# Attention masks moved to VectorE, latent heads reordered, four fixed places for split weights, four pairs for turned probabilities

## The chip, the cores and the metric

One core of a Trainium2 chip runs the whole program in one launch. The metric is the time of one execution on the device in microseconds (us); lower is better. Engines are named as in the profile: PE is TensorE, DVE VectorE, ACT ScalarE, POOL GpSimd, SP SyncE. Each works through its own instructions in order and waits for others by semaphores.

## The reference, cut to what matters

512 tokens of width 1024 go through two blocks in fp32. The first has a recurrent branch and a sliding-window attention side by side, an MLP and a gated embedding. The second has two layers: AB (eight dilated-mixture heads and eight latent heads) and C (eight differential heads), each followed by a layer norm, a convolutional FFN, another layer norm and a gated embedding.

```python
# window attention (16 heads, blocks of 128 queries, 256 keys)
s = jnp.where(valid, s, -jnp.inf)
m = jnp.maximum(jnp.max(s, axis=-1, keepdims=True), sink)
e = jnp.exp(s - m)
probs = e / (jnp.sum(e, axis=-1, keepdims=True) + jnp.exp(sink - m))
# latent heads of AB
cq = rms_norm(h[..., o3:o4], q_norm, RMS_EPS)
qb = (cq @ w_q_up).reshape(B, S, B_HEADS, B_NOPE + B_ROPE)
q_pe = apply_rope(qb[..., B_NOPE:], cos_b, sin_b, B_ROPE)
kv = (ckv @ w_kv_up).reshape(B, S, B_HEADS, B_NOPE + B_V)
out_b = dense_attention(qb, kb, vb, (B_NOPE + B_ROPE) ** -0.5)
```

The dilated mixture is three windowed softmaxes joined by their log-sum-exps. In both kernels it is one softmax over all 512 keys with one additive mask, whose entries hold the logarithm of how many patterns see a pair, or a very negative number.

## The kernel before, in words

**Products.** Every fp32 operand is split into a rounded part `hi` and a rest `lo`, and a product is three matmuls into one PSUM bank: hi x hi, lo x hi, hi x lo (L1226, L1227, L1228). The 2872 weight tiles come in 359 chunks of eight. A chunk is loaded by SP (512 KB, L1985), rounded by ACT (`w_hi`, L1401; in a few stretches by DVE, L1590), and its rest is made by POOL (`w_lo`, L1915). Split chunks stand in places of 128x1024: three fixed ones (`SPLIT_SLOTS`), and two more that lie in `mask_hi` and `mask_lo` (`EXTRA_A`, `EXTRA_B`; in the trace such chunks are named mask_hi and mask_lo). `slot_on` and `slot_off` switch the two on and off in the plan: four places up to the end of window attention, five in the rest of block one, three from the first embedding of the second block through the mixture heads, four in the latent heads, five from the product `ab_w_out` through the FFN, four in the next embedding and layer C, five again to the end.

**Order.** `make_plan` (L279) writes one list of steps, and each engine's program walks it and issues its part of every step. `weave` (L258) mixes generators into the list by the share of each that is done: for every head slot the products of one head, the softmax of a head before it and the value products of a third run interleaved. POOL and ACT put the roundings of a new chunk between their other work as soon as the plan says a place is free.

**Window attention** (`window_softmax`, `window_values`). For two heads and 128 queries, `scores1` is three matmuls of 256 keys for each head (L1304 to L1306) and a fourth, identity times band mask (L1307), 64 in all. DVE takes the negative maximum of both heads (L1664), ACT the exponentials with their sums from the bank (L1456).

**Softmax of AB and C** (`softmax_map`, `times_values`). A unit is a head. For each of four query tiles: `scores`, in the mixture heads with two more matmuls, identity times `mask_hi` and `mask_lo` (L1334, L1335, 32 of each); DVE negative maximum (L1780); ACT exponential with its sum (L1523); DVE reciprocal (L1786) and scaling (L1789). When all four are scaled, PE turns one 128-column block of each into a bank (`turn`, L1232, out of t_tiles), ACT rounds it (pt_hi, L1426), DVE takes the rest (pt_lo, L1609), and PE multiplies by the values (`pv`). Turned probabilities have two pairs in the mixture heads (`pt`) and three in latent and C heads (`ptx`, which is mask_hi and mask_lo). With three pairs the order is turn 0, 1, 2, pv 0, turn 3, pv 1, and so on.

**Latent heads** (`qkv_latent`). For each: product q_up; DVE multiplies it by rstd (L1809, 128x512) and its rotary rows by the sine (L1811, 32x512); POOL multiplies by the cosine (L1969) and adds (L1971); ACT splits lat_q (L1426, 96x512). Then product kv_up, DVE L1814, split lat_k (64x512). `head_values` turns the values (L1232 out of m_tiles), once for a head.

**Layer norm.** DVE adds the product to x (L1763), POOL sums the eight tiles of x (`x_sum`, L1975), PE reduces the sum over the partitions (L1374).

## Time and profile before

| | |
|---|---|
| runs | 2626.74, 2630.08, 2632.47 us, median 2630.08 us |
| profiled execution | 2629.4 us, its span 2628.1 us |
| PE busy | 2458.3 us, 94% of the span |
| chain of waits | PE 71%, DVE 11%, ACT 8%, POOL 6% |
| weights moved | 359 loads of 512 KB |

The span runs from the first to the last instruction of the profiled execution; 1.3 us lie around it. A busy matmul of 512 columns shows as some 0.39 us, yet the next starts 0.23 us behind it at full clock: they overlap, and the distance between starts is what one costs. [...]

### The profile page before, as it was taken

What the parts mean: (1) busy time and instruction counts of PE and PEld (TensorE: products, weight loads), DVE (VectorE), ACT (ScalarE), POOL (GpSimd) and SP (SyncE); (2) the same over time, 40 slices, a digit from 0 to 9 for tenths busy, and PEclk for the clock granted to TensorE, in tenths of its full rate; (3) what the DMA queues carried; (4) which work ended last, traced back from release to release, by engine and by line L of the source; (5) the groups of instructions that cost most, each with busy time, mean ns of one, the idle gap of its engine ahead of it and who ended that gap; (6) DMA issues with size and microseconds to landing.
All of it is one profiled execution on the core that took longest, in us unless ns stands there. A gap on an engine that the chain in (4) does not pass through costs nothing.

```text
span 2628.1 us, 28273 instructions
## 1 busy us (share of the span) xinstructions
PE 2458.3 (94%) x10820; PEld 1957.3 (74%) x10820; DVE 1112.4 (42%) x1795; ACT 1066.9 (41%) x1705; POOL 1138.3 (43%) x570
## 2 busy tenths in 40 slices
PE   5989998999999998998778999999899998999999
PEld 4667776877888876676566888888667776888887
DVE  4656467331222134554563413125477744312134
ACT  3453347533223334344442523234455644423233
POOL 5322455564444445333434444444544424444452
PEclk8999998999999999998888999999999998999999
DMA  3101222322223222111002233322211112323331
GB/s 130 41 25 49 81 80 72 102 96 86 94 92 112 97 87 65 41 48 38 32 17 72 81 104 98 98 96 65 90 57 57 50 55 66 103 96 97 99 96 62
DMA packets 57013, 198.95 MB, mean 76 GB/s; under 512 B 6448, under 2 KB 6832, under 8 KB 56880
## 3 DMA queue, kind: packets, MB, share of 16 engines
q1 hardware_dynamic: 55584, 194.87, 23.2%
q10 hardware_dynamic: 1296, 2.27, 0.2%
q8 instruction: 87, 1.43, 0.2%
q14 instruction: 46, 0.38, 0.0%
HBM read 195.02 MB, written 2.10 MB: 75 GB/s over the span
## 4 chain that ended last, share of the span: by engine, by line
PE 71%; DVE 11%; ACT 8%; POOL 6%; issue 3%; DMA 1%; DVEq 0%; POOLq 0%; ACTq 0%; SPq 0%
PE bank L1226 21%; PE bank L1227 21%; PE bank L1228 21%; PE bank L1232 2%; POOL w_lo L1915 1%; DVE t_tiles L1774 1%; POOL t_tiles L1975 1%; DVE stats_sb L1780 1%; ACT w_hi L1401 1%; ACT t_tiles L1523 1%; DVE pt_lo L1609 1%; PE bank L1369 1%; DMA m_tiles<-in_p 1%; PE bank L1279 1%; ACT qk_hi L1426 1%
## 5 line engine op out<-in xcount | busy, mean ns | idle before, releaser
L1915 POOL TENSOR_TENSOR w_lo<-w_raw,w_hi 128x1024 fp32r<-128x1024 f32 x238 | 572.6, 2407 | 775.5 <-ACT w_hi L1401 747.7
L1915 POOL TENSOR_TENSOR mask_lo<-w_raw,mask_hi 128x1024 fp32r<-128x1024 f32 x121 | 292.8, 2421 | 325.6 <-ACT mask_hi L1401 314.7
L1226 PE MATMUL bank<-a_hi,w_hi 128*128 128x512 f32 x996 | 403.7, 405 | 19.3 <-POOL a_lo L1942 13.8
L1228 PE MATMUL bank<-a_hi,w_lo 128*128 128x512 f32 x996 | 394.4, 396 | 0.0
L1227 PE MATMUL bank<-a_lo,w_hi 128*128 128x512 f32 x996 | 394.2, 396 | 0.0
L1226 PE MATMUL bank<-h_hi,w_hi 128*128 128x512 f32 x864 | 348.0, 403 | 10.3 <-issue 5.1
L1227 PE MATMUL bank<-h_lo,w_hi 128*128 128x512 f32 x864 | 338.8, 392 | 0.0
L1228 PE MATMUL bank<-h_hi,w_lo 128*128 128x512 f32 x864 | 338.6, 392 | 0.0
L1401 ACT ACTIVATE w_hi<-w_raw 128x1024 fp32r<-128x1024 f32 x226 | 237.1, 1051 | 219.6 <-PE bank L1228 182.3
L1226 PEld LDWEIGHTS bank<-a_hi,w_hi 128*128 128x128 f32 x996 | 191.3, 192 | 62.4 <-issue 23.2
L1228 PEld LDWEIGHTS bank<-a_hi,w_lo 128*128 128x128 f32 x996 | 190.7, 191 | 41.8
L1227 PEld LDWEIGHTS bank<-a_lo,w_hi 128*128 128x128 f32 x996 | 191.5, 192 | 38.6 <-issue 1.2
L1763 DVE SCALAR_TENSOR_TENSOR x_resid<-x_resid,bank 128x512 f32<-128x512 f32 x104 | 71.0, 684 | 329.1 <-PE bank L1228 329.1
L1226 PE MATMUL bank<-a_hi,mask_hi 128*128 128x512 f32 x516 | 205.3, 398 | 0.7 <-DVE a_lo L1841 0.7
L1226 PEld LDWEIGHTS bank<-h_hi,w_hi 128*128 128x128 f32 x864 | 163.9, 190 | 56.0 <-issue 22.9
L1228 PE MATMUL bank<-a_hi,mask_lo 128*128 128x512 f32 x516 | 202.4, 392 | 0.0
L1227 PE MATMUL bank<-a_lo,mask_hi 128*128 128x512 f32 x516 | 202.3, 392 | 0.0
L1227 PEld LDWEIGHTS bank<-h_lo,w_hi 128*128 128x128 f32 x864 | 164.0, 190 | 35.4 <-issue 2.9
L1228 PEld LDWEIGHTS bank<-h_hi,w_lo 128*128 128x128 f32 x864 | 163.6, 189 | 34.8
L1226 PE MATMUL bank<-h_hi,mask_hi 128*128 128x512 f32 x432 | 171.1, 396 | 4.5 <-DVE h_lo L1609 3.4
L1228 PE MATMUL bank<-h_hi,mask_lo 128*128 128x512 f32 x432 | 168.7, 390 | 0.0
L1227 PE MATMUL bank<-h_lo,mask_hi 128*128 128x512 f32 x432 | 168.7, 390 | 0.0
(314 smaller groups left out, 3926.4 us busy)
## 6 DMA issues: line engine op xcount, KB each, us to landing
w_raw<-in_weights SPq DMA_DIRECT2D x359, 512.0 KB, 3.5
x_resid<-in_x ACTq DMA_DIRECT2D x8, 256.0 KB, 9.5
out<-x_resid SPq DMA_DIRECT2D x8, 256.0 KB, 2.1
...
```

The lines of the kernel that those rows point to most:

```text
L1226: pe.matmul(out, w_parts[0], x_parts[0], start=start, stop=False)
L1227: pe.matmul(out, w_parts[0], x_parts[1], start=False, stop=False)
L1228: return pe.matmul(out, w_parts[1], x_parts[0], start=False, stop=stop)
L1232: done = pe.transpose(out[:, i * P:(i + 1) * P], tile, ident)
L1279: done = pe.matmul(bank[:, tt * s.n:(tt + 1) * s.n], ap(part)[:, tt * P:(tt + 1) * P], cols, start=i == 0, stop=i == len(s.buf) - 1)
L1369: done = pe.matmul(var[:, at + tt:at + tt + 1], tile[:, tt * P:(tt + 1) * P], ones[:, 0:1], start=start and tt == 0, stop=stop and tt == 3)
L1401: act.activation(hi, raw[:, x % RAW_SLOTS, :], ACT.Copy).then_inc(*up("w_rounded_act", "w_hi", x))
L1426: act.activation(pair(s.buf)[0][rows], ap(s.tmp)[rows], ACT.Copy).then_inc(*up("act_rounded", "hi", op, i))
L1523: act.activation(ap(s.buf), bank, ACT.Exp, bias=st[:, 0:1], accum_out=st[:, 1:2]).then_inc(*up("act_value", "exp", *s.key))
L1609: dve.tensor_tensor(lo[rows], ap(s.tmp)[rows], f32(hi[rows]), ALU.subtract).then_inc(*up("dve_rest", "lo", op, i))
L1763: dve.scalar_tensor_tensor(x_sb[:, n, :], x_sb[:, n, :], s.arg, bank, ALU.mult, ALU.add).then_inc(*up("dve_value", "x", stage, n))
L1915: pool.tensor_tensor(lo, raw[:, x % RAW_SLOTS, :], f32(hi), ALU.subtract).then_inc(*signal("w_rest", "w_lo", x))
```

## The change: masks, places, pairs and the latent heads

What it does:

1. **Masks.** The matmuls L1307, L1334 and L1335 go. `mask` is one plain fp32 buffer of 128x896, into which SP loads the band and later a staircase of the mixture mask, two loads in place of four. DVE adds the mask and takes the maximum in one operation (`tensor_tensor_reduce`: bank plus mask, times -1, running minimum) that writes the masked negative scores to SBUF: one for each head in window attention (64), one for each query tile in the mixture heads (32). It stands for two instructions, the pass and a 128x1 read of the accumulator. The exponential reads SBUF in place with scale -1, and the bank is free when DVE has passed. The step `masks`, in which ACT and POOL split the mask (L1519, L1964, four each), goes.
2. **Places.** `w_hi` and `w_lo` have four fixed places from start to end. The two extra ones and their switching go.
3. **Pairs.** Turned probabilities have four pairs (three `pt` and one tile of `h` or `a`). `times_values` issues the four turns, then the four value products, and `weave` is told 8 steps from 0.05 on instead of 5 from 0.12 (12 for 8 in the last slot; in layer C 9 for 6 and 14 for 11).
4. **Latent heads.** A new step `root_table` multiplies cosine and sine into rstd once (two DVE operations of 32x512). Per head the DVE multiplication by it is followed by one DVE addition of 32x512; the sine product and both POOL operations go. Split lat_q moves behind kv_up and split lat_k.

The diff, cut to its core:

```diff
-RAW_SLOTS, SPLIT_SLOTS = 3, 3
-EXTRA_A, EXTRA_B = SPLIT_SLOTS, SPLIT_SLOTS + 1
+RAW_SLOTS, SPLIT_SLOTS = 3, 4
...
-    pt = [("pt", i) for i in range(2)]
+    pt = [("pt", i) for i in range(3)]
...
-            before = p.this_bank(b, ("exp1", g, i, jj))
+            before = p.this_bank(b, ("nmax1", g, i, jj, 1))
...
-    slots_freed = slot_off(EXTRA_A) + slot_off(EXTRA_B)
-    for qt in range(4):
-        p.add("load_mask", qt, n=qt, buf=t[2 + qt], before=p.take(t[2 + qt], ("mask_hi", qt), ("mask_lo", qt)))
+    p.add("load_mask", before=(("nmax1", 1, 7, 1, 1),))
     embed(0, "ple", h, "ab", a, (("tile", "ab_latent", 5),), True)
-    p.add("masks", buf=tuple(t[2:6]), before=slots_freed)
...
-            before = p.this_bank(b, ("exp", unit, qt))
+            before = p.this_bank(b, ("masked" if mask else "exp", unit, qt))
...
-        behind, moved = len(room) - 1, []
-        for ct in range(4 + behind):
+        moved = []
+        for ct in range(8):
             if ct < 4:
...
-                dst = p.next_of(f"pt{len(room)}", room)
+                dst = room[ct]
...
-            if ct >= behind:
-                c = ct - behind
+            else:
+                c = ct - 4
...
+        p.add("root_table", before=(("rstd", "q_lat"), ("kpe_rot",)))
...
-        p.add("q_up", hh, n=hh, bank=got[0], buf=m[0], tmp=m[1],
-              before=p.take(m[0], ("hi", "lat_q", hh), ("lo", "lat_q", hh)), before_tmp=p.take(m[1], ("q_rot", hh)))
-        p.split("lat_q", hh, q_dst, m[0], (("q_rot", hh),), free, rows=slice(0, B_DIM))
+        p.add("q_up", hh, n=hh, bank=got[0], buf=m[hh % 2], before=p.take(m[hh % 2], ("hi", "lat_q", hh), ("lo", "lat_q", hh)))
...
             p.add("copy_kpe", hh, n=hh, buf=k_dst, before=k_free)
+        p.split("lat_q", hh, q_dst, m[hh % 2], (("q_rot", hh),), free, rows=slice(0, B_DIM))
...
-        weave((part, steps), (softmax, 4), (values, 8 if slot == n_ab + 2 else 5, 0.12))
+        weave((part, steps), (softmax, 4), (values, 12 if slot == n_ab + 2 else 8, 0.05))
...
-    slot_on(EXTRA_B, ("pv", 15, 3))
...
-                    pe.matmul(out, q_lo[rows, cols], k_hi[rows, keys], start=False, stop=False)
-                    done = pe.matmul(out, ident_r[:, :], band_r[:, 2 * P - width:2 * P], start=False, stop=True)
+                    done = pe.matmul(out, q_lo[rows, cols], k_hi[rows, keys], start=False, stop=True)
...
-                if mask:
-                    q.wait_ge(("mask_hi", 3), ("mask_lo", 3))
-                    pe.matmul(bank, ident_r[:, :], mask_hi[:, qt, :], start=False, stop=False)
-                    done = pe.matmul(bank, ident_r[:, :], mask_lo[:, qt, :], start=False, stop=True)
...
+            elif s.kind == "scores" and s.arg[3]:
+                at = 3 * P - s.n * P
+                q.wait_ge(("scores", *s.key), ("load", "mask", 1), *s.before)
+                dve.tensor_tensor_reduce(ap(s.buf), bank, mask[:, at:at + S], -1.0, NO_MAXIMUM, ALU.add, ALU.min, stat(s.i)[:, 0:1]
+                                         ).then_inc(*up("dve_value", "masked", *s.key))
...
-                q.wait_ge(("q_up_in", hh), ("sin", "b"), *s.before_tmp)
-                dve.tensor_tensor(ap(s.tmp)[PE_ROWS], ap(s.buf)[ROT_ROWS], sin_t[ROT_ROWS], ALU.mult).then_inc(*up("dve_value", "q_sin", hh))
+                q.wait_ge(("q_up_in", hh))
+                dve.tensor_tensor(ap(s.buf)[PE_ROWS], ap(s.buf)[PE_ROWS], ap(s.buf)[ROT_ROWS], ALU.add).then_inc(*up("dve_value", "q_rot", hh))
...
-                pool.tensor_tensor(raw_q, raw_q, cos_t[PE_ROWS], ALU.mult).then_inc(*signal("pool_value", "q_cos", hh))
-                q.wait_ge(("q_cos", hh), ("q_sin", hh))
-                pool.tensor_tensor(raw_q, raw_q, ap(s.tmp)[PE_ROWS], ALU.add).then_inc(*signal("pool_value", "q_rot", hh))
```

**How it moves instructions.** The first place is on PE in the mixture heads, between the fourth scores of head 4 and the first turn of its probabilities (t_tiles). Before, the fourth scores are followed by a value product and three weight products, of which the last is shown, then the value turn of another head and the first scores of head 5:

```order
L1226 MATMUL bank<-a_hi,w_hi 128x512
L1227 MATMUL bank<-a_lo,w_hi 128x512
L1228 MATMUL bank<-a_hi,w_lo 128x512
L1232 MATMUL bank<-mats,m_tiles 128x128 x4
L1226 MATMUL bank<-qk_hi 128x512
L1227 MATMUL bank<-qk_lo,qk_hi 128x512
L1228 MATMUL bank<-qk_hi,qk_lo 128x512
L1334 MATMUL bank<-mask_hi,ident_r 128x512
L1335 MATMUL bank<-mask_lo,ident_r 128x512
L1232 MATMUL bank<-mats,t_tiles 128x128 x4
```

Now, from the last matmul of the fourth scores on:

```order
L1205 MATMUL bank<-qk_hi,qk_lo 128x512
L1203 MATMUL bank<-h_hi,v_hi 128x512
L1204 MATMUL bank<-h_lo,v_hi 128x512
L1205 MATMUL bank<-h_hi,v_lo 128x512
L1203 MATMUL bank<-a_hi,w_hi 128x512
L1204 MATMUL bank<-a_lo,w_hi 128x512
L1205 MATMUL bank<-a_hi,w_lo 128x512
L1203 MATMUL bank<-a_hi,w_hi 128x512
L1204 MATMUL bank<-a_lo,w_hi 128x512
L1205 MATMUL bank<-a_hi,w_lo 128x512
L1209 MATMUL bank<-mats,t_tiles 128x128 x4
```

Between the fourth scores and the first turn there are now one value product and two weight products; the value turn, a weight product and the scores of the next head come behind it.

The second place is the same one in latent head 4 (its lines read alike, with the values' pairs named v_hi). Before, two value products stand between the fourth scores and the first row shown:

```order
L1226 MATMUL bank<-a_hi,w_hi 128x512
L1227 MATMUL bank<-a_lo,w_hi 128x512
L1228 MATMUL bank<-a_hi,w_lo 128x512
L1232 MATMUL bank<-mats,m_tiles 128x128 x4
L1226 MATMUL bank<-qk_hi 128x512
L1227 MATMUL bank<-qk_lo,qk_hi 128x512
L1228 MATMUL bank<-qk_hi,qk_lo 128x512
L1226 MATMUL bank<-a_hi,w_hi 128x512
L1227 MATMUL bank<-a_lo,w_hi 128x512
L1228 MATMUL bank<-a_hi,w_lo 128x512
L1232 MATMUL bank<-mats,t_tiles 128x128 x4
```

Now, the fourth scores first:

```order
L1203 MATMUL bank<-qk_hi 128x512
L1204 MATMUL bank<-qk_lo,qk_hi 128x512
L1205 MATMUL bank<-qk_hi,qk_lo 128x512
L1203 MATMUL bank<-a_hi,v_hi 128x512
L1204 MATMUL bank<-a_lo,v_hi 128x512
L1205 MATMUL bank<-a_hi,v_lo 128x512
L1203 MATMUL bank<-a_hi,w_hi 128x512
L1204 MATMUL bank<-a_lo,w_hi 128x512
L1205 MATMUL bank<-a_hi,w_lo 128x512
L1209 MATMUL bank<-mats,m_tiles 128x128 x4
L1209 MATMUL bank<-mats,t_tiles 128x128 x4
```

The first turn (t_tiles) stands right behind the turn of the values (m_tiles): one value product and one weight product lie between it and the scores, where two value products, two weight products and the scores of the next head did.

The third place is ACT in a latent head: `qk_hi` 96x512 is the rounding of lat_q and 64x512 that of lat_k, `t_tiles` the exponential, pt_hi and mask_hi (now pt_hi, a_hi) turned probabilities. Before:

```order
L1523 ACTIVATE t_tiles,stats_sb<-bank,stats_sb 128x512
L1426 ACTIVATE mask_hi<-bank 128x512
L1426 ACTIVATE qk_hi<-m_tiles 96x512
L1523 ACTIVATE t_tiles,stats_sb<-bank,stats_sb 128x512
L1426 ACTIVATE pt_hi<-bank 128x512
L1401 ACTIVATE w_hi<-w_raw 128x1024
L1426 ACTIVATE qk_hi<-m_tiles 64x512
L1426 ACTIVATE pt_hi<-bank 128x512
```

Now:

```order
L1391 ACTIVATE pt_hi<-bank 128x512
L1483 ACTIVATE t_tiles,stats_sb<-bank,stats_sb 128x512
L1391 ACTIVATE pt_hi<-bank 128x512 x2
L1483 ACTIVATE t_tiles,stats_sb<-bank,stats_sb 128x512
L1366 ACTIVATE w_hi<-w_raw 128x1024
L1391 ACTIVATE qk_hi<-m_tiles 64x512
L1391 ACTIVATE qk_hi<-m_tiles 96x512
L1391 ACTIVATE a_hi<-bank 128x512
```

The rounding of lat_q stood ahead of an exponential and of turned probabilities; it now stands behind them and behind that of lat_k.

## Rows read from the trace of the kernel before

**Rows 1.** The page: busy time by engine, and the chain of waits.
```profile
PE 2458.3 (94%) x10820; PEld 1957.3 (74%) x10820; DVE 1112.4 (42%) x1795; ACT 1066.9 (41%) x1705; POOL 1138.3 (43%) x570
...
PE 71%; DVE 11%; ACT 8%; POOL 6%; issue 3%; DMA 1%; DVEq 0%; POOLq 0%; ACTq 0%; SPq 0%
```

**Rows 2.** The table by stretch: start:end, length, busy us (instructions), clock, DMA share, GB/s.
```profile
80.00:290.00 210.00, 196.01 (x912) 146.90 (x912) 129.67 (x324) 92.22 (x248) 51.06 (x27) 0.95 0.12 38
1040.00:1200.00 160.00, 157.69 (x681) 113.63 (x680) 78.15 (x143) 68.44 (x130) 51.54 (x28) 0.99 0.16 48
1237.70:1369.10 131.40, 97.67 (x411) 75.44 (x410) 74.37 (x143) 53.62 (x116) 50.92 (x34) 0.85 0.07 21
1960.40:2197.00 236.60, 220.43 (x1051) 166.16 (x1049) 147.98 (x261) 124.76 (x232) 105.67 (x60) 0.94 0.18 56
```

**Rows 3.** The timeline, one pair of window scores: start, length, engine, line, tiles.
```profile
216.87 0.38 PE L1307 MATMUL bank<-mask_hi,ident_r 128*128 128x256 f32 x1
...
217.18 0.38 PE L1304 MATMUL bank<-qk_hi,h_hi 64*128 64x256 f32 x1
...
217.72 0.38 PE L1307 MATMUL bank<-mask_hi,ident_r 128*128 128x256 f32 x1
...
217.94 0.40 PE L1226 MATMUL bank<-a_hi,w_hi 128*128 128x512 f32 x1
```

**Rows 4.** Groups of VectorE, 100 to 700 us: instruction, count, busy, mean ns, idle before.
```profile
L1664 DVE TENSOR_REDUCE stats_sb<-bank 128x2 f32<-128x512 f32 x24 | 16.5, 686 | 10.8 <-PE bank L1307 10.7
```

**Rows 5.** The same view, 1040 to 1200 us.
```profile
L1654 DVE TENSOR_TENSOR v_lo<-bank,v_hi 128x256 fp32r<-128x256 f32 x7 | 2.9, 418 | 6.2 <-ACT v_hi L1447 6.2
```

**Rows 6.** The timeline from the fourth scores of a mixture head.
```profile
1096.29 0.39 PE L1228 MATMUL bank<-qk_hi,qk_lo 64*128 64x512 f32 x1
...
1097.19 0.40 PE L1226 MATMUL bank<-pt_hi,v_hi 128*128 128x512 f32 x1
...
1098.09 0.69 DVE L1648 TENSOR_TENSOR m_tiles<-m_tiles 128x512 f32<-128x512 f32 x1 [1.57 <-POOL m_tiles L1955]
...
...
1099.42 0.69 ACT L1523 ACTIVATE t_tiles<-bank,stats_sb 128x512 f32<-128x512 f32 x1
...
1100.00 0.20 ACT L1523 ACTIVATION_READ_ACCUMULATOR t_tiles<-bank,stats_sb 128x1 f32 x1
...
1100.43 0.96 DVE L1789 TENSOR_SCALAR t_tiles<-t_tiles,stats_sb 128x512 f32<-128x512 f32 x1
```

**Rows 7.** The timeline, a turned probability tile that waited, and the product behind it.
```profile
1059.36 0.87 PE L1232 MATMUL bank<-mats,t_tiles 128*128 128x128 f32 x4 [1.14 <-DVE t_tiles L1789]
...
1060.45 0.63 PE L1227 MATMUL bank<-a_lo,w_hi 128*128 128x512 f32 x1
...
1063.28 0.40 PE L1228 MATMUL bank<-a_hi,w_lo 128*128 128x512 f32 x1
```

**Rows 8.** The timeline, two gaps of TensorE around the embedding's end.
```profile
1000.70 0.76 PE L1226 MATMUL bank<-h_hi,w_hi 128*128 128x512 f32 x1 [5.08 <-issue]
...
1020.28 5.10 POOL L1964 TENSOR_TENSOR mask_lo<-t_tiles,mask_hi 128x512 fp32r<-128x512 f32 x4 [2.53 <-ACT mask_hi L1519]
...
1027.78 0.47 PE L1226 MATMUL bank<-a_hi,w_hi 128*128 128x512 f32 x1 [3.02 <-issue]
```

**Rows 9.** The timeline in the latent heads.
```profile
1237.68 1.05 PE L1232 MATMUL bank<-mats,m_tiles 128*128 128x128 f32 x4
...
1267.78 0.63 ACT L1426 ACTIVATE qk_hi<-m_tiles 96x512 fp32r<-96x512 f32 x1 [4.71 <-POOL m_tiles L1971]
...
1270.41 0.66 PE L1232 MATMUL bank<-mats,t_tiles 128*128 128x128 f32 x4 [3.50 <-DVE pt_lo L1609]
...
1369.10 0.60 PE L1232 MATMUL bank<-mats,m_tiles 128*128 128x128 f32 x4
```

**Rows 10.** The timeline at the layer norm behind the latent heads.
```profile
1427.60 2.79 POOL L1915 TENSOR_TENSOR mask_lo<-w_raw,mask_hi 128x1024 fp32r<-128x1024 f32 x1
...
1435.63 2.08 PE L1374 MATMUL bank<-t_tiles,mats 128*128 128x512 f32 x2 [9.93 <-POOL t_tiles L1975]
```

133 lines of the change are left out of this document (50 added, 83 removed).

## The prediction, made before the changed kernel was run

> **What bounds the kernel now.** I read the page first: PE is busy 94% of the span and carries 71% of the chain of waits, DVE, ACT and POOL 25% together [rows 1]. So matmuls taken off PE count nearly in full wherever it runs without a gap, and elsewhere only if what it waits for gets no later. The table by stretch says where that is [rows 2]: in the mixture heads (1040 to 1200 us) PE is busy 157.69 of 160 at clock 0.99; in window attention (80 to 290) 196.01 of 210; in layer C 220.43 of 236.6; in the latent heads (1237.7 to 1369.1) only 97.67 of 131.4, at clock 0.85. DVE, ACT and POOL are under 63% in all of them (PEld, the weight loads, overlaps PE). Then I went into the timeline at the places the change touches. All sums are made against the profiled 2629.4 us, 0.7 under the median of the runs. Forecasts within 0.2% (5 us) of the old time count as no change, since a measurement here tells no more.
>
> **Window masks.** The band matmul moves the next start by 0.31 us in the first head of a pair (216.87 to 217.18) and by 0.22 in the second (217.72 to 217.94) [rows 3]: 0.53 a pair. 24 of the 32 pairs have 256 keys; for the eight with 128 I take 0.35: 12.7 + 2.8 = 15.5 us off PE. DVE pays: its 686 ns maximum over both heads [rows 4] becomes two passes of 256 columns (418 ns for such a PSUM pass with a tensor operand [rows 5]) and two accumulator reads (none is made by DVE in this trace; nearest is ACT's, 0.20 [rows 6]; the lower bound is nothing). That is 1.24 us, 0.55 more in the chain from scores to probabilities. DVE is busy 129.67 of 210 there [rows 2] and has room, but PE already loses 14 us of the stretch, and part of the saving becomes a longer wait. I take 11, between 3 (half a microsecond late in most pairs) and 16.
>
> **Mixture masks.** From the last product matmul of the scores to the next product are 0.90 us (1096.29 to 1097.19) [rows 6], where 0.23 separates two matmuls: 0.67 x 32 = 21.4 us off a PE that has no gaps. On DVE a maximum over 512 columns (686 ns, rows 4) becomes a pass of about the same length and a read of 0.2 or less, and the turn order moves. The first turn of a head stood behind a value product, three weight products, a value turn and the scores of the next head; now only a value and two weight products lie before it, 3 x 0.69 us. In the head of rows 6, counted from 1096.29, PE would stand there 2.3 us later, at 1098.6. The probabilities cannot: DVE adds the rotation of the next head first, and it waits for POOL until 1098.09 [rows 6]; then come the maximum, ACT's exponential at 1099.42, the scaling at 1100.43, which takes 0.96 beside POOL, so 1101.4. That is a wait of 2.8 us, where there was none. Three heads of the eight have this rotation in the way: 8.4 us. In the others the chain alone (0.69 maximum, 0.2 read, 0.69 exponential, 0.2, a scaling of 0.5) is 0.5 us longer than the matmuls ahead: about 2 us. Less the 1.1 us waited now [rows 7], 9.3. And the clock: after that 1.14 us wait a matmul took 0.63 us, and 0.40 again from 1063.28 on [rows 7], so PE fell to its lower level for close to 4 us, in which starts lie nearly twice as far apart: 1.7 us for each long wait, 5 in all. Net 21.4 - 9.3 - 5 = 7 us, between -6 (each of eight heads waits 2.8 and is slow behind it: 8 x 3.4 = 27) and +18 (no new wait shows).
>
> [...]
>
> **Places and the mask's split.** PE stood still 5.08 us before 1000.70 and 3.02 before 1027.78 [rows 8]. The first falls where the fifth and fourth places have just been taken away, so a chunk is rounded late. In the second, POOL makes `mask_lo` for 5.10 us [rows 8] while a chunk's rest waits. With four places and no split, both should go: 8 us, and one more for the half-rate matmuls behind the first (0.76 us, rows 8): 9, between 3 and 11.
>
> **Latent heads.** Seven heads lie between two turns of values at 1237.68 and 1369.10 [rows 9]: 131.4 us, 18.8 each. In one of them ACT stands 4.71 us at the rounding of lat_q, for POOL's addition [rows 9], the turned probabilities queue behind it, and the third turn comes 3.50 us late [rows 9]; half-rate matmuls follow. After the change DVE adds in one short pass, and lat_q's rounding stands behind lat_k's: that wait goes. PE alone needs 97.67 x 0.85 = 83 us at full clock [rows 2], 11.9 a head. Late next are two things. Turn 0 now comes 1.9 us behind the fourth scores (two products, one turn) and its probabilities about 3.5: 1.6 us. And value product 3 waits for the rest of the fourth pair, since four turned tiles need 4 x 0.69 of DVE between its maxima: 1.3, my estimate from the same durations. 14.8, and one more for slow clock behind them: 15.8 a head, so 7 x 3.0 = 21 us. Bounds: 48 (131.4 - 83) and 8 (only one of the waits goes).
>
> **Layer norms.** At 1435.63 PE has waited 9.93 us for POOL's sum of x [rows 10]. POOL works without a pause there, and one of its jobs is a chunk's rest for the place just switched on (1427.60, 2.79 us). In the new order it is gone between the sums: 2.7 us earlier, and the same behind layer C: 5. Against that, the FFN after each of four norms starts with four chunks ready instead of five, and the fourth is only rounded behind ACT's part of the norm. A chunk that comes a rest too late costs 2.8 us [rows 10]; a third of it, since the rest may be partly hidden, is my estimate: -4 in all, between 0 and -10.
>
> **Layer C.** The first turn moves forward here as well, across the scores of the next head. Nothing else is taken from PE. Between 0 and -8 (1 us for each head): -3. Mask loads (two for four), the two `root_table` passes and ACT's constants lie beside running matmuls: nothing. If the matmul cover were gone they would cost under 2 us.
>
> Sum: 11 + 7 + 9 + 21 + 5 - 4 - 3 = 46, so 2583.4 in the profile, **2584**.
>
> **Rivals.**
> 1. *The new waits at the first turn eat most of it* (20%). For it: rows 6 and the clock behind rows 7; every attention head gets the shorter distance. Mixture -2, latent 14, window 6, C -6, the rest 10: 22 us, 2608. Against: in the latent heads the removed wait is so much longer.
> 2. *The latent heads become bound by PE* (13%): the chain overlaps better than I walked it, 12.5 us a head, 44 instead of 21: 2561. For it: no engine but PE is over 57% busy there [rows 2].
> 3. *The masked pass is much dearer than a maximum* (7%): at 1.4 us for 512 columns instead of 0.9, DVE's chain sets window and mixture heads, both gains go (-18) : 2602. No row has this operation.
> 4. *Slower* (7%): the probabilities are late for turn 0 in all 24 heads of AB and C, each 2.8 us and 1.7 of half rate behind it: 24 x 4.5 = 108, against at most 15.5 + 21.4 + 9 + 5 + 48 = 99 gained, and 4 at the FFNs: 2642. It decides from 4 us a head on. Against it: only three mixture heads have the POOL wait of rows 6 in their way.
>
> My forecast has 53%. Latent heads carry half of the gain and decide most. The range takes in rivals 2 and 3 and most of 1: 2560 to 2622. Faster by over 0.2% are the forecast, rivals 1 to 3 but for a little of 1: 0.88; same 0.05; slower 0.07.
>
> **What would show it.** Right: latent heads some 16 us apart, no ACT wait before the rounding of lat_q, PE waits at the t_tiles turn of 1 to 3 us there and in mixture heads with half-rate matmuls behind them; PE busy some 25 to 30 us less; gaps at 1000 and 1027 gone; a wait of about 7 us at both norms. Wrong: masked passes over 1 us, new PE waits for w_lo at the start of the FFNs, a layer C more than 8 us longer, or latent heads still at 18 us because value product 3 waits.

## The result, and the profile after

The changed kernel takes 2615.11 us (median of 4 runs, 2611.79 to 2618.76) where the kernel before took 2631.14 in the same session: a ratio of 0.9932, 95% interval 0.9914 to 0.9951. It is 16 us faster, and 46 were forecast. Its profiled execution has a span of 2617.1 us, 11.0 under the one of before.

From the page of the changed kernel, busy time by engine and the chain of waits:

```profile
PE 2426.8 (93%) x10692; PEld 1929.7 (74%) x10692; DVE 1117.1 (43%) x1925; ACT 1069.6 (41%) x1699; POOL 1109.3 (42%) x550
...
PE 61%; DVE 17%; ACT 10%; POOL 5%; issue 5%; DMA 1%; DVEq 0%; POOLq 0%; ACTq 0%; SPq 0%
```

PE is busy 31.5 us less than before [rows 1], which is about what the removed matmuls had, but only 11.0 us of span went, and PE's share of the chain fell from 71% to 61% while DVE's rose from 11% to 17%. So the work was taken off, and waits, most of them for DVE, stand in most of its place. The table by stretch (start:end, length, busy us, clock, DMA share, GB/s; window attention, mixture heads, latent heads, five heads of layer C):

```profile
80.00:285.00 205.00, 179.85 (x851) 135.15 (x852) 132.85 (x419) 94.09 (x248) 51.19 (x28) 0.95 0.12 39
1036.00:1200.00 164.00, 154.12 (x639) 109.42 (x638) 85.12 (x176) 71.22 (x132) 53.05 (x28) 0.95 0.15 47
1234.00:1343.00 109.00, 88.52 (x410) 69.06 (x408) 73.20 (x143) 53.54 (x116) 27.66 (x18) 0.92 0.07 20
1933.00:2095.00 162.00, 151.59 (x730) 110.97 (x728) 111.24 (x205) 93.72 (x177) 68.51 (x40) 0.98 0.16 51
```

Against [rows 2] the mixture heads have PE busy 154.12 of 164 at clock 0.95 instead of 157.69 of 160 at 0.99, and the latent heads 88.52 of 109 at 0.92 instead of 97.67 of 131.4 at 0.85.

All kernels here send the 2872 weight tiles through PE in the same order. The start of each tile's last matmul can therefore be read from any two traces and compared, tile for tile. The lengths of stages between such marks, worked out from the traces (us; in brackets the first tile; "again" is the changed kernel run a second time, the numbers e1 to e11 are the experiments below):

```
stage (weight tiles)                  before  changed  again    e1     e2     e3     e4     e5     e6     e7     e8    e10    e11
start, up to window attention (0)       75.6     75.7   75.3   75.0   76.7   75.2   76.7   74.6   75.0   75.9   75.4   76.4   76.6
window attention (48)                  192.4    186.1  186.0  186.0  184.2  186.0  185.9  185.9  186.0  192.4  186.1  187.3  186.9
rest of block one (156)                711.8    719.0  719.1  718.9  718.2  718.9  718.8  718.9  715.2  716.2  718.9  718.3  715.0
first embedding (1132)                  42.3     34.6   36.2   36.3   36.3   34.6   34.7   36.2   34.7   36.2   34.7   36.2   34.7
mixture heads (1172)                   167.2    170.3  165.6  157.2  165.5  162.0  170.3  157.2  162.1  155.8  170.2  156.4  153.7
into the latent heads (1292)            27.8     29.3   31.4   26.7   31.3   26.7   29.2   26.7   26.8   26.8   29.3   30.9   26.7
latent heads (1300)                    146.1    120.9  120.8  134.2  119.6  122.4  148.2  122.8  122.4  122.3  120.9  120.1  123.8
end of layer AB (1340)                  46.6     46.8   46.9   46.6   46.8   46.8   46.9   46.8   46.8   46.8   46.8   46.9   46.8
layer norm behind it (1396)             34.1     33.4   32.3   32.2   32.6   33.0   33.3   32.5   34.1   33.0   33.2   32.1   35.9
FFN to the second embedding (1412)     454.5    457.8  458.2  458.2  460.3  461.8  457.8  455.9  454.4  457.1  456.6  458.5  456.2
layer C, its heads (2040)              205.7    220.4  216.1  205.7  205.3  219.6  218.2  204.7  205.7  205.0  218.5  216.3  205.8
end of layer C (2202)                   55.5     54.6   55.2   55.5   54.0   56.3   55.2   55.5   55.5   54.0   55.7   55.2   55.5
layer norm behind it (2258)             35.8     33.7   33.0   33.0   33.4   32.9   32.8   33.2   35.9   33.5   33.0   32.9   35.8
FFN and third embedding (2274)         414.7    416.8  416.7  416.8  421.5  418.3  421.6  421.6  414.7  416.8  421.7  416.8  414.7
```

The stages that gained are window attention (6.3), the first embedding (7.7) and the latent heads (25.2). Those that lost are the rest of block one (7.2), the mixture heads and the way out of them (4.6, in the second run 2.0), the two FFN stretches (5.4) and the heads of layer C (14.7, in the second run 10.4). The norms gave 2.8.

Each of these differences can be taken apart. "Waits" is the idle time of PE in the stage, out of the trace. "Clock" is the length of the stage times what its mean granted clock is short of 1: an estimate of what the half rate cost, a little too high where PE was idle anyway. Half rate is a clock of 0.50: in the kernel before it is 0.50 from 1061 to 1063 us, where matmuls of 512 columns start 0.43 us apart, and 1.00 from 216 to 220 us, where they start 0.23 apart. "Rest" is what remains, above all the matmuls. All numbers are the changed kernel less the kernel before, in us, and each is rounded by itself; in brackets, the second run.

| stage | length | waits | clock | rest |
|---|---|---|---|---|
| window attention | -6.3 (-6.4) | +11.2 (+11.1) | -1.7 (-1.7) | -15.7 (-15.8) |
| rest of block one | +7.2 (+7.3) | +2.8 (+2.6) | +5.1 (+6.8) | -0.8 (-2.1) |
| first embedding | -7.7 (-6.1) | -4.3 (-4.2) | -5.1 (-3.4) | +1.7 (+1.6) |
| mixture heads | +3.1 (-1.6) | +10.2 (+8.8) | +6.8 (+3.4) | -14.0 (-13.9) |
| into the latent heads | +1.5 (+3.6) | +3.5 (+3.4) | 0.0 (+3.4) | -2.0 (-3.3) |
| latent heads | -25.2 (-25.3) | -14.5 (-15.8) | -13.7 (-11.9) | +3.0 (+2.5) |
| layer C, its heads | +14.7 (+10.4) | +9.5 (+9.4) | +5.1 (0.0) | +0.1 (+1.1) |
| the two FFN stretches | +5.4 (+5.7) | +6.0 (+5.2) | -1.7 (0.0) | +1.2 (+0.5) |

**Window attention.** Two of the groups of DVE in the changed kernel between 80 and 285 us, each shape by itself (count, busy us, mean ns of one, idle before):

```profile
L1626 DVE CUSTOM_DVE_ANT_0 t_tiles<-bank,mask 128x256 f32<-128x256 f32 x48 | 18.2, 416 | 2.7 <-PE bank L1276 2.7
...
L1626 DVE DVE_READ_ACCUMULATOR2_ANT stats_sb<- 128x1 f32 x64 | 5.2, 82 | 0.0
```

The first is the masked pass over one head, the second the accumulator read behind each of the 64 passes. A masked pass of 256 columns is 416 ns and its accumulator read 82, so a pair takes 1.0 us for the 0.69 of [rows 4]. PE's waits in the stretch rose from 14.0 us to 24.6. They stand less at the pairs themselves than where DVE's other work comes later: 10.8 for 7.2 at the turns of the spread inverse roots of the head norms (m_tiles L1587), 8.5 for 4.1 at pt_lo, 5.3 for 2.7 at others. Between the marks of the stage the waits rose by 11.2 and the matmuls took 15.7 less, so 4.5 are left; with 1.7 less lost to the clock that is the 6.3 measured.

**Mixture heads.** The masked pass there and its read, from the same view of the changed kernel between 1036 and 1200 us:

```profile
L1742 DVE CUSTOM_DVE_ANT_0 t_tiles<-bank,mask 128x512 f32<-128x512 f32 x28 | 19.3, 689 | 31.6 <-PE bank L1205 31.2
...
L1742 DVE DVE_READ_ACCUMULATOR2_ANT stats_sb<- 128x1 f32 x28 | 2.3, 82 | 0.0
```

689 ns is what the plain maximum took (688 ns, L1780 between 1040 and 1200 us of the kernel before). But the matmuls gave less than was summed. The timeline of the changed kernel from the last matmul of scores into a value product:

```profile
1069.71 0.39 PE L1205 MATMUL bank<-qk_hi,qk_lo 64*128 64x512 f32 x1
...
1070.02 0.50 PE L1203 MATMUL bank<-pt_hi,v_hi 128*128 128x512 f32 x1
...
1070.36 0.39 PE L1204 MATMUL bank<-pt_lo,v_hi 128*128 128x512 f32 x1
```

Behind this product over 64 partitions the first two matmuls over 128 partitions start 0.31 and 0.34 us apart, at full clock (1.00 from 1069 to 1074 us), and only then 0.23 (1070.59). Before, the mask matmuls stood behind the scores and took these two distances on themselves: 0.32 and 0.34 us (1096.29, 1096.61, 1096.95). So from the last matmul of the scores to the second one of the next product are 0.66 us now and 1.13 before (the middle values of the stage), 0.475 a tile and not 0.67: 15.2 us for 32, not 21.4. 28 of the 32 lie between the marks of the stage, 13.3 us of it.

Then the waits. The first turn of mixture head 0:

```profile
1051.92 1.26 POOL L1922 TENSOR_TENSOR m_tiles<-m_tiles,cos_sb 128x512 f32<-128x512 f32 x1
...
1053.28 0.69 DVE L1608 TENSOR_TENSOR m_tiles<-m_tiles 128x512 f32<-128x512 f32 x1 [2.52 <-POOL m_tiles L1922]
...
1053.89 0.68 DVE L1742 CUSTOM_DVE_ANT_0 t_tiles<-bank,mask 128x512 f32<-128x512 f32 x1
...
1054.50 0.08 DVE L1742 DVE_READ_ACCUMULATOR2_ANT stats_sb<- 128x1 f32 x1
...
1054.61 0.72 ACT L1479 ACTIVATE t_tiles<-t_tiles,stats_sb 128x512 f32<-128x512 f32 x1
...
1055.66 0.92 DVE L1756 TENSOR_SCALAR t_tiles<-t_tiles,stats_sb 128x512 f32<-128x512 f32 x1
...
1056.63 0.96 PE L1209 MATMUL bank<-mats,t_tiles 128*128 128x128 f32 x4 [4.14 <-DVE t_tiles L1756]
...
1057.25 0.77 PE L1203 MATMUL bank<-a_hi,w_hi 128*128 128x512 f32 x1
```

POOL makes the cosine product behind a weight rest, DVE adds the rotation at 1053.28 and only then comes to the masked pass of the fourth tile; the turn waits 4.14 us and the matmuls behind it are at half rate: the next two, at 1057.82 and 1058.25, start 0.43 us apart, at clock 0.50. Heads 2 and 4 wait 2.12 and 2.13 us in the same way. This is the chain of [rows 6]. One more wait is not at a turn of probabilities. It is at the turn of values just ahead of head 0, here first in the kernel before, then in the changed kernel:

```profile
1039.74 0.66 PE L1232 MATMUL bank<-mats,m_tiles 128*128 128x128 f32 x4 [0.46 <-ACT m_tiles L1527]
```

```profile
1035.74 0.66 PE L1209 MATMUL bank<-mats,m_tiles 128*128 128x128 f32 x4 [2.80 <-ACT m_tiles L1487]
```

In the second run it is 1.74 us. ACT's copy of the values stands there behind its rounding of a rotated tile, and that again behind DVE's addition and POOL's cosine product (1032.47, 1033.85, 1034.57, 1035.11). On the way into the latent heads a wait for a sum of DVE (m_tiles L1577) is 8.79 us for 6.73, and one of 1.43 us for ACT's rstd_sb is new.

**Latent heads.** Turns of waiting tiles and value products:

```profile
1233.40 0.65 PE L1209 MATMUL bank<-mats,t_tiles 128*128 128x128 f32 x4 [1.30 <-DVE t_tiles L1756]
...
1246.55 0.47 PE L1203 MATMUL bank<-h_hi,v_hi 128*128 128x512 f32 x1 [3.48 <-DVE h_lo L1569]
...
1249.78 1.12 PE L1209 MATMUL bank<-mats,t_tiles 128*128 128x128 f32 x4 [0.73 <-DVE t_tiles L1756]
...
1263.63 0.60 PE L1209 MATMUL bank<-mats,m_tiles 128*128 128x128 f32 x4
...
1278.05 0.47 PE L1203 MATMUL bank<-a_hi,v_hi 128*128 128x512 f32 x1 [2.61 <-DVE a_lo L1569]
...
1340.60 0.60 PE L1209 MATMUL bank<-mats,m_tiles 128*128 128x128 f32 x4
```

The rounding of lat_q no longer waits (in [rows 9] 4.71 us). What is left are waits of mostly 1.2 us at the first turn and of 0.4 to 2.6 us at the fourth value product (the pair a_hi, a_lo); the 3.48 us at 1246.55 are the same wait in the last mixture head. Turns of values stand at 1263.63, and five heads later at 1340.60: 15.4 us a head, 15.8 was forecast. The stage has 14.5 us less of waits and 13.7 less lost to half rate, so the clock gave about half of its gain.

**Layer C.** Three turns of probabilities from two head slots:

```profile
1968.34 0.66 PE L1209 MATMUL bank<-mats,t_tiles 128*128 128x128 f32 x4 [1.23 <-DVE t_tiles L1761]
...
1977.25 0.66 PE L1209 MATMUL bank<-mats,t_tiles 128*128 128x128 f32 x4 [0.84 <-DVE m_tiles L1872]
...
1999.75 0.66 PE L1209 MATMUL bank<-mats,t_tiles 128*128 128x128 f32 x4 [1.26 <-DVE t_tiles L1761]
```

In each slot the first turn waits 1.2 us for the last scaled tile, and a later one 0.84 us for DVE's scaling of a head's output (m_tiles L1872). Before, there was one wait of 0.48 us in a slot, for ACT. A slot is 31.4 us (1968.34 to 1999.75); before, those waits of 0.48 us stood at 1959.03 and 1988.66, 29.6 apart. Over all heads of C the waits rose from 6.9 to 16.3 us in both runs; the other 5.1 us of the first run are the clock.

**Places.** Four weight products of block one waited for a chunk:

```profile
410.30 0.47 PE L1203 MATMUL bank<-a_hi,w_hi 128*128 128x512 f32 x1 [0.93 <-POOL w_lo L1882]
...
469.40 0.47 PE L1203 MATMUL bank<-a_hi,w_hi 128*128 128x512 f32 x1 [0.46 <-issue]
...
476.05 0.47 PE L1203 MATMUL bank<-a_hi,w_hi 128*128 128x512 f32 x1 [0.93 <-issue]
...
482.32 0.47 PE L1203 MATMUL bank<-a_hi,w_hi 128*128 128x512 f32 x1 [0.56 <-ACT w_hi L1366]
```

They stood without a wait before. Together they are 2.9 us, and the waits of this stage rose by 2.8 in all; the greater part of its 7.2 us, 5.1, is the clock, 0.972 in the mean for 0.978. The end of the first embedding:

```profile
1021.13 0.47 PE L1203 MATMUL bank<-a_hi,w_hi 128*128 128x512 f32 x1 [3.44 <-DVE a_lo L1569]
```

Both gaps of [rows 8] are gone, 8.1 us, but two weight tiles ahead of where the second one stood PE now waits 3.44 us for the last tile of x. The waits of the stage fell by 4.3 us only. The clock gave 5.1 (3.4 in the second run): it stands at 1.00 (0.95) where it was 0.88. The norm behind AB, and the FFN behind it:

```profile
1406.19 2.07 PE L1339 MATMUL bank<-t_tiles,mats 128*128 128x512 f32 x2 [7.92 <-POOL t_tiles L1931]
...
1444.07 0.47 PE L1203 MATMUL bank<-a_hi,w_hi 128*128 128x512 f32 x1 [1.57 <-ACT w_hi L1366]
```

PE waits 7.92 us for the sum of x, 2.0 less than in [rows 10], and then loses 1.57 for a chunk that was rounded late. The same stands at 2211.92 (1.55) and 2585.43 (1.53); at 1817.57 (1.54) it stood before too (1.53), since there were four places there already.

### The profile page after: what moved, and what is told of

Its sections match the earlier page's. It is cut to its first block, busy times and chain, and to the rows that moved or that the text cites. A ratio compares the mean times of both kernels' runs of the same rounds, so it can differ in the third digit from the quotient of the medians.

```text
span 2617.1 us, 28076 instructions
## 1 busy us (share of the span) xinstructions
PE 2426.8 (93%) x10692; PEld 1929.7 (74%) x10692; DVE 1117.1 (43%) x1925; ACT 1069.6 (41%) x1699; POOL 1109.3 (42%) x550
## 4 chain that ended last, share of the span: by engine, by line
PE 61%; DVE 17%; ACT 10%; POOL 5%; issue 5%; DMA 1%; DVEq 0%; POOLq 0%; ACTq 0%; SPq 0%
PE bank L1203 19%; PE bank L1205 18%; PE bank L1204 18%; PE bank L1209 3%; POOL w_lo L1882 2%; ACT w_hi L1366 2%; DVE stats_sb L1747 2%; DVE t_tiles L1756 1%; POOL t_tiles L1931 1%; DVE t_tiles L1736 1%; DVE pt_lo L1569 1%; POOL m_tiles L1922 1%; ACT t_tiles L1417 1%; DVE x_resid L1806 1%; PE bank L1334 1%
## 5 line engine op out<-in xcount | busy, mean ns | idle before, releaser
L1882 POOL TENSOR_TENSOR w_lo<-w_raw,w_hi 128x1024 fp32r<-128x1024 f32 x359 | 864.9, 2412 | 1138.4 <-ACT w_hi L1366 1101.6
L1203 PE MATMUL bank<-a_hi,w_hi 128*128 128x512 f32 x1512 | 616.1, 407 | 26.7 <-POOL a_lo L1909 13.6
L1204 PE MATMUL bank<-a_lo,w_hi 128*128 128x512 f32 x1512 | 596.9, 395 | 0.0
L1205 PE MATMUL bank<-a_hi,w_lo 128*128 128x512 f32 x1512 | 596.7, 395 | 0.0
L1203 PE MATMUL bank<-h_hi,w_hi 128*128 128x512 f32 x1296 | 519.6, 401 | 13.1 <-DVE rstd_sb L1606 4.8
L1205 PE MATMUL bank<-h_hi,w_lo 128*128 128x512 f32 x1296 | 508.0, 392 | 0.0
L1204 PE MATMUL bank<-h_lo,w_hi 128*128 128x512 f32 x1296 | 507.7, 392 | 0.0
L1366 ACT ACTIVATE w_hi<-w_raw 128x1024 fp32r<-128x1024 f32 x339 | 354.8, 1050 | 331.4 <-PE bank L1205 315.5
L1203 PEld LDWEIGHTS bank<-a_hi,w_hi 128*128 128x128 f32 x1512 | 289.2, 191 | 101.3 <-issue 35.3
L1205 PEld LDWEIGHTS bank<-a_hi,w_lo 128*128 128x128 f32 x1512 | 288.6, 191 | 62.3
L1209 PE MATMUL bank<-mats,t_tiles 128*128 128x128 f32 x524 | 88.6, 296 | 38.2 <-DVE t_tiles L1756 15.7
L1391 ACT ACTIVATE h_hi<-t_tiles 128x512 fp32r<-128x512 f32 x54 | 34.1, 632 | 150.1 <-DVE t_tiles L1608 40.5
```

Source lines behind the costliest of these rows:

```text
L1203: pe.matmul(out, w_parts[0], x_parts[0], start=start, stop=False)
L1204: pe.matmul(out, w_parts[0], x_parts[1], start=False, stop=False)
L1205: return pe.matmul(out, w_parts[1], x_parts[0], start=False, stop=stop)
L1209: done = pe.transpose(out[:, i * P:(i + 1) * P], tile, ident)
L1366: act.activation(hi, raw[:, x % RAW_SLOTS, :], ACT.Copy).then_inc(*up("w_rounded_act", "w_hi", x))
L1391: act.activation(pair(s.buf)[0][rows], ap(s.tmp)[rows], ACT.Copy).then_inc(*up("act_rounded", "hi", op, i))
```

## The experiments

Each kernel is run against the kernel before, which took 2634.6 to 2634.9 us in all three sessions of experiments. Ratios compare best; the changed kernel run again had 0.992.

**e9: how far runs differ.** No edit.

> The changed kernel once more, beside the others of this study. Both theories: 0.993 of before. It shows how far the stages of one kernel differ from run to run: the stages should be within 1 us, save those in which the clock falls by chance.

2612.05 us, 0.992 (0.9904 to 0.9937). Half of the stages agree within 0.5 us. The first embedding, the norm behind AB and the way into the latent heads differ by 1.6, 1.1 and 2.1, the mixture heads by 4.7 and the heads of C by 4.3, more than was expected. The waits at the first turns are the same (4.14, 2.13 and 2.12 us); of the 4.7 us, 3.4 are the clock and 1.4 other waits, the turn of values above all (1.74 for 2.80 us). A difference under 5 us in these two stages tells nothing by itself. In the last stage 416.8 to 421.6 come up for the same code, with the same waits (3.9 to 4.0 us) at clock 1.00 to 0.99; the 414.7 are the kernels that have five places there.

**e1, e2, e3: the order of turns.**

```diff
-        for ct in range(8):
+        for ct in range(4 + behind):
...
-            else:
-                c = ct - 4
+            if ct >= behind:
+                c = ct - behind
...
-                                [*pt, h[7] if i < 8 else a[6]], out_free(i))
+                                (pt[0:2]) if i < 8 else (pt), out_free(i))
...
-        weave((part, steps), (softmax, 4), (values, 12 if slot == n_ab + 2 else 8, 0.05))
+        weave((part, steps), (softmax, 4), (values, *(((8) if slot == n_ab + 2 else 5, 0.12) if vals >= n_a else (5, 0.12))))
```

`behind` is again one less than the number of pairs. e1 does this everywhere (C with 6 and 11 for 9 and 14), e2 in C alone, e3 in the mixture heads alone.

> The changed kernel with the turns and value products in the order of before in every head (two pairs in the mixture heads, three in latent heads and layer C). Theory (early turns cost what the masks save in the mixture heads, and 15 us in layer C): layer C 13 to 16 us shorter than in the changed kernel, the mixture heads 6 to 12 us shorter, latent heads within 5 us, in all 2590 to 2597 us. Rival (layer C is longer for lack of the fifth place for weights, or because the pairs lie elsewhere): within 3 us of 2615.

> The old order of turns in layer C alone. Theory: 13 to 16 us off the changed kernel, so 2600, and no wait of a turn of probabilities for the last scaled tile there. Rival (layer C had the same four places in both kernels, but its weights are late): unchanged, 2615.

> The old order of turns in the mixture heads alone, with two pairs. Theory: the waits of 4.1, 2.1 and 2.1 us and the half-rate matmuls behind them go: 8 to 12 us off, 2605. Rival (the masked pass on VectorE is what makes the probabilities late, wherever the turn stands): at most 3 us off.

e1 took 2601.41 us, 0.9872 (0.9859 to 0.9885); e2 2602.21, 0.987 (0.9854 to 0.9885); e3 2606.29, 0.9897 (0.9883 to 0.9911). Against 0.992 to 0.993 for the changed kernel, C gives back 13 to 16 us and the mixture heads 6 to 9. In the table the heads of C return to 205.7 in e1 and 205.3 in e2. The mixture heads fall to 157.2 in e1 and only to 162.0 in e3, whose order is the same there; the way out of them, 29.3 and 31.4 in the changed kernel, is 26.7 in both. The interval of e3 just overlaps that of the second run of the changed kernel, but its two stages are 8 to 11 us shorter and its waits at the first turns are 2.15, 0.36 and 0.36 us for 4.14, 2.12 and 2.13. The rivals of all three fall. Not all of e3's theory holds: the wait of head 0 was to go and is still 2.15. e1 missed its forecast by 4 us, and its latent heads show why: 134.2 us, not 121. Two waits of latent heads in e1:

```profile
1263.39 0.66 PE L1210 MATMUL bank<-mats,t_tiles 128*128 128x128 f32 x4 [2.31 <-DVE pt_lo L1570]
...
1269.23 0.47 PE L1204 MATMUL bank<-pt_hi,v_hi 128*128 128x512 f32 x1 [1.37 <-DVE pt_lo L1570]
```

With the old order and three pairs a turn waits for the rest of an earlier one (2.31 us here) and one or two value products of each head again for their own. Whether the order or the fourth pair takes these waits away, no run tells: here the two always come together.

**e4: the latent heads' rotation as before.**

```diff
-        p.add("root_table", before=(("rstd", "q_lat"), ("kpe_rot",)))
...
+        p.split("lat_q", hh, q_dst, m[0], (("q_rot", hh),), free, rows=slice(0, B_DIM))
...
+                dve.tensor_tensor(ap(s.tmp)[PE_ROWS], ap(s.buf)[ROT_ROWS], sin_t[ROT_ROWS], ALU.mult).then_inc(*up("dve_value", "q_sin", hh))
...
+                pool.tensor_tensor(raw_q, raw_q, cos_t[PE_ROWS], ALU.mult).then_inc(*up("pool_value", "q_cos", hh))
+                q.wait_ge(("q_cos", hh), ("q_sin", hh))
+                pool.tensor_tensor(raw_q, raw_q, ap(s.tmp)[PE_ROWS], ALU.add).then_inc(*up("pool_value", "q_rot", hh))
```

> The changed kernel with the latent heads' rotation and split as before (sine on VectorE, cosine and sum on GpSimd, lat_q ahead of kv_up), but the new order of turns. Theory (the wait of ScalarE for the rotation made these heads long): 18 to 26 us slower than the changed kernel, 2633 to 2641. Rival (the four pairs and the early turns shortened the latent heads): at most 8 us slower.

2643.64 us, 1.0034 (1.0021 to 1.0048): 27 to 30 us slower than the changed kernel, 27.3 of it in the latent heads (148.2), where ACT again waits 3.62 to 5.59 us at each lat_q. With e1 this makes a square (its first corner is the kernel before, which differs in its places too): old rotation and old turns 146.1, old rotation and new turns 148.2, new rotation and old turns 134.2, both new 120.9. The new turns are worth nothing (2 us lost) while ScalarE stands at lat_q, and 13 us once it doesn't; the rotation is worth 12 without them and 27 with them. The rival falls as a cause by itself, but half of the gain needs both. The rotation and the later split of lat_q were always changed together, so their shares stay open.

**e5: the new turns in the latent heads alone.** The edit of e1 with `[*pt, a[6]]`, 8 and 0.05 kept for the latent heads.

> The changed kernel with the old order of turns in the mixture heads (two pairs) and in layer C (three pairs), and the new order with four pairs in the latent heads only. Theory (the early turns pay only where the heads are not bound by TensorE, and cost in the two other places): stages add up, so 13 us less in the mixture heads and 15 in layer C than in the changed kernel, with the latent heads at 121 us as there: 0.983 of before, 2590 us where before takes 2635. Rival (the first run with all old turns lost 13 us in the latent heads by chance of the order around them): 0.987 of before, like that run.

2592.18 us, 0.9844 (0.983 to 0.9857). The stages add up as expected, and the rival falls: mixture heads 157.2, latent heads 122.8, heads of C 204.7.

**e6: a fifth place.**

```diff
+EXTRA = SPLIT_SLOTS
...
+    slot_on(EXTRA, ("pv1", 1, 7, 1))
...
+    slot_off(EXTRA)
...
+    slot_on(EXTRA, ("pv", 15, 3))
...
+        return tuple(part[:, 0:2, :].rearrange("p a b -> p (a b)") for part in (pt_hi, pt_lo))
```

> The kernel of e5 with a fifth place for split weights, which lies in two of the pairs for turned probabilities, from the end of window attention to the embedding between the blocks, in the FFN behind layer AB and from the end of layer C on. Theory (the fixed four places starve TensorE in these stretches): the rest of block one 7 us shorter, about 2 us less behind each norm, in all 9 to 12 us less than e5. Rival (the longer rest of block one comes from what window attention leaves in the queues, since it now ends earlier): within 3 us of e5.

2588.85 us, 0.9829 (0.9816 to 0.9842), 3 us less than e5 where 9 to 12 were expected, with intervals that overlap. The total is within the rival's 3 us, but the stages say more: the mixture heads, whose code is that of e5, happened to take 4.9 us longer (3.4 of it the clock), and the last stage 6.9 less, 4.8 of which is the step between 421.6 and 416.8 that the same code shows (e9). The rest of block one is 3.7 us shorter, half of what was expected; the waits for chunks at 410 to 482 us are gone in it. The place also gives back what the norms had gained: 34.1 and 35.9 us again, as POOL makes one more rest between the sums of x (pt_lo, 2.78 us at 1386.26), and about as much is won in the FFNs behind them (1.5 in the first, 2.1 in the last against its usual 416.8). Over a norm and its FFN a place more or less comes out even within 2 us.

**e7: the band mask on TensorE.**

```diff
-                    done = pe.matmul(out, q_lo[rows, cols], k_hi[rows, keys], start=False, stop=True)
+                    pe.matmul(out, q_lo[rows, cols], k_hi[rows, keys], start=False, stop=False)
+                    done = pe.matmul(out, ident_r[:, :], band_r[:, 2 * P - width:2 * P], start=False, stop=True)
```

The maximum and the exponential then read the bank, as before.

> The kernel of e5 with the band mask of window attention as a matmul again, and the maximum and the exponential from the bank. Theory (the band matmuls cost TensorE some 15 us, half of which comes back as longer waits for VectorE): window attention 6 to 8 us longer, 192 us as before, in all 4 to 8 us slower than e5. Rival (the end of window attention only moves a wait into the next stretch): the rest of block one gives it back, within 2 us of e5.

2598.32 us, 0.9871 (0.9847 to 0.9894), with runs from 2591 to 2611: the total is inconclusive. Its stages are not: window attention 192.4 us, 6.5 longer and just as before, and the rest of block one 716.2, 2.7 shorter. So the band mask's move is worth 6.5 us, of which the next stretch takes 2.7, and both theories had a part of it. The waits of PE in window attention are 12.8 us, as in the kernel before, and 24.0 with the mask on VectorE.

**e8: the first turn of layer C later.**

```diff
-              (diff_values(slot - 2) if 0 <= slot - 2 < C_HEADS else None, 14 if slot == C_HEADS + 1 else 9))
+              (diff_values(slot - 2) if 0 <= slot - 2 < C_HEADS else None, 14 if slot == C_HEADS + 1 else 9, 0.05))
```

> The changed kernel with one number changed: in layer C the interleaving of the value products starts at 0.05 of the slot, so the first turn stands behind nine weight products, the value turn and the next scores instead of eight weight products, while all four turns still come ahead of the four value products. Theory (it is the place of the first turn that costs): 10 to 14 us of the 15 in layer C come back, 2602. Rival (four turns in front of the value products cost, by VectorE and ScalarE having four tiles in flight): at most 3 us come back.

2613.37 us, 0.9928 (0.9915 to 0.994): no change, and the heads of C take 218.5, between the 220.4 and 216.1 of the two runs of the changed kernel. The theory falls, and the rival holds. The timeline shows what stands in the place of the wait for the scaled tile, with a matmul at half rate behind it (0.63 us, and the next one starts 0.43 us after it):

```profile
1938.85 0.66 PE L1209 MATMUL bank<-mats,t_tiles 128*128 128x128 f32 x4 [2.70 <-DVE pt_lo L1569]
...
1970.60 0.66 PE L1209 MATMUL bank<-mats,t_tiles 128*128 128x128 f32 x4 [2.75 <-DVE pt_lo L1569]
...
1971.42 0.63 PE L1204 MATMUL bank<-h_lo,w_hi 128*128 128x512 f32 x1
```

The waits at the first turns are gone, and another turn of a slot waits 2.70 and 2.75 us for a rest of turned probabilities. All four turns of a head go through two banks (5 and 6), and a bank is free only when ScalarE has rounded and VectorE has taken the rest of the tile in it. With four turns ahead of the value products there are fewer steps of other work between them than in the old order, where turn 3 stands behind the first value product. Moving the first turn only trades one wait for the other.

**e10, e11: the mixture heads' rotation on VectorE.**

```diff
+                if s.key[0] == "ab_":
+                    q.wait_ge(*s.before, ("cos", "a"), *s.before_tmp)
+                    dve.tensor_tensor(ap(s0), ap(src), cos_t, ALU.mult).then_inc(*up("dve_value", "rot_cos", *s.key))
...
-            elif s.kind == "rotate":
+            elif s.kind == "rotate" and s.key[0] != "ab_":
                 src, s0, _ = s.buf
```

e10 makes this edit in the changed kernel, e11 in that of e6.

> The changed kernel with the mixture heads' rotation made by VectorE alone (its cosine product moves from GpSimd, eight operations of 0.7 us). Theory (the long waits at the first turn of heads 0, 2 and 4 come from VectorE standing behind GpSimd's cosine product, which stands behind a weight rest): they fall from 4.1, 2.1 and 2.1 us to below 1.5 each, the mixture heads from 170 to 161 to 165 us. Rival (the first turn is early by itself, and the rotation only happens to stand there): the waits keep their length within 0.7 us, since VectorE now does one more pass ahead of the last maximum.

> The kernel of e6 (old order of turns in the mixture heads and layer C, fifth place) with that rotation on VectorE. Theory: the one wait of 2.1 us left in mixture head 0 goes with the slow clock behind it, 2 to 5 us less than e6, 2585. Rival (there TensorE bounds the mixture heads, and VectorE's extra pass only makes another tile late): within 2 us of e6.

e10 took 2603.12 us, 0.9882 (0.9866 to 0.9898), 10 us less than the changed kernel, with mixture heads of 156.4 us. The first turns of heads 0, 2 and 4:

```profile
1051.39 1.12 PE L1209 MATMUL bank<-mats,t_tiles 128*128 128x128 f32 x4 [2.68 <-DVE t_tiles L1759]
...
1091.22 0.66 PE L1209 MATMUL bank<-mats,t_tiles 128*128 128x128 f32 x4 [0.98 <-DVE t_tiles L1759]
...
1129.65 0.66 PE L1209 MATMUL bank<-mats,t_tiles 128*128 128x128 f32 x4 [0.99 <-DVE t_tiles L1759]
```

The waits fall from 4.14, 2.12 and 2.13 to 2.68, 0.98 and 0.99. So 1.1 to 1.5 us of each came from the way over GpSimd; what is left is the early turn. Head 0 stayed above the 1.5 that the theory gave, and yet the stage came out 5 to 9 us shorter than it said. The theory had left out the turn of values ahead of head 0, whose wait went as well; with it PE waits 5.7 us in the stage for 13.0 (11.6 in the second run), and 1.7 us go to the clock for 8.5 (5.1). The rival falls. e11 took 2584.17 us, 0.981 (0.9792 to 0.9829), the fastest of all, with 153.7 us in the mixture heads. Its first turns in heads 0 and 2, for which e6 had waits of 2.14 and 0.35:

```profile
1047.59 0.66 PE L1227 MATMUL bank<-mats,t_tiles 128*128 128x128 f32 x4 [0.68 <-DVE t_tiles L1784]
...
1084.85 0.66 PE L1227 MATMUL bank<-mats,t_tiles 128*128 128x128 f32 x4 [0.19 <-DVE t_tiles L1784]
```

Its interval overlaps that of e6; the shorter waits are shown, a gain of 5 us over e6 is not quite: e7, with the order of e6 in the mixture heads and the rotation over GpSimd, had 155.8 us there.

## Why the prediction was wrong

The direction was right and the time lies in the range, but the gain was 16 us (17.8 in the profile of the second run, 11.0 in the first) and not 46. By its own terms:

- **Window masks, 11 forecast, 6.3 measured.** The saving on PE was sized right (15.5 for 15.7) and the pass was cheaper than taken (1.0 us a pair, not 1.24). Mis-sized is how much of 0.3 us more of DVE a pair comes back: PE's waits rose by 11.2 us in 32 pairs, 0.35 a pair, so all of it, against the 4.5 that the forecast took off. The rest of block one then loses 2.7 us for it (e7).
- **Mixture masks, 7 forecast, a loss of 2.0 to 4.6 measured.** This is the first step that failed: the masks' saving was to outweigh the new waits. The mechanism was right to the place, three long waits at the first turns of heads 0, 2 and 4, behind the rotation, half rate behind them (e3, e10), but its sizes were off. The matmuls gave 15.2 us and not 21.4, for the two long start distances behind the scores stayed (0.32 and 0.34 us before, 0.31 and 0.34 now), with other matmuls in them; 13.3 of that in this stage. Head 0 waits 4.14 us and not 2.8, since its distance is two weight products without a value product in front. The wait of 2.80 us at the turn of values, behind the same rotation, was not in the sum at all. The clock was sized about right, 6.8 us and in the second run 3.4, where 5 were forecast. With 13.3 saved, 10.2 more of waits (12.9 for 2.7 by the list of waits) and 6.8 of clock, the heads themselves should lose 3.7 us; they lost 3.1. The rest, 1.5 and 3.6 us, was lost on the way into the latent heads, where e1 has none of it. The lower bound of -6 is not what its own words give: a wait of 2.8 and 1.7 of half rate are 4.5 a head, as in the fourth rival, and not 3.4.
- **Places and mask split, 9 forecast, 7.7 and 6.1 measured.** Right in that both gaps are gone, near in size by luck: 3.44 us of wait came back in another place, and the clock gave 5.1 (3.4) where 1 was forecast.
- **Latent heads, 21 forecast, 25.2 measured,** and 15.4 us a head for 15.8. Right, with the two late things named. The sum took seven heads, and there are eight: at 3.0 each it would have been 24. That the new order with its fourth pair carries half of it was not seen; e1 and e4 show it.
- **Norms, 5 forecast, 2.8 and 4.6 measured.** Right; e6 shows it by its opposite.
- **The FFNs, -4 forecast, -5.4 measured.** Right: three of the four norms have a new late chunk of 1.5 to 1.6 us behind them.
- **The rest of block one, nothing forecast, -7.2 measured.** This is the second step that failed: the count of places was read for the norms and the mixture heads, where it changes, but the longest stretch with five places is block one, from the end of window attention on. e6 gives 3.7 us of it back and e7 2.7. If the two add up, 0.8 stays open; no run has both. Only 2.8 of the 7.2 are waits, 5.1 are the clock, and each of e6 and e7 gets most of its share from the clock (3.4 us). What lowers the clock there, no run shows.
- **Layer C, -3 forecast, -14.7 and -10.4 measured.** The third step that failed, and the largest. The loss was bounded by 1 us for each head, the earliness of the first turn. The waits of a slot are 1.2 and 0.84 us for 0.48, 9.4 more in all heads, and e8 shows that the order of four turns through two banks costs without an early first turn: with the first turn later nothing came back, and a turn waited 2.7 us for a bank. The prediction looked at the first turn only. Its bound of -8 was too tight; e2 shows that the order of turns is all of it. The row that the prediction read for C [rows 2] runs to 2197 us and so takes in the norm behind it, with a wait of 10.28 us at 2187.09; in the heads alone PE waited 6.9 of 205.7 us, and there was little room for anything late.

Of the rivals the first came nearest: it let new waits at the turns eat most of the gain and gave 2608, with C at -6 and latent heads at only 14. The slower case did not come since the latent heads gained by the same turns. The change adds 130 instructions of DVE (1925 for 1795), and 96 of its instructions are now accumulator reads, in the trace instructions of their own of 82 ns. DVE's busy time rose by 4.7 us in the whole program (1117.1 for 1112.4). The forecast took 4.5 us off for the longer passes of window attention, and that was too little, for there they cost PE 11.2 us of waits (e7); in layer C, which has no masks, the loss is the order of turns alone.
